# Expert combine with its first weighting on ScalarE, and the next layer's first norm and projection by token ranges

**Trace summary.** The page is one execution under the profiler, slowest core; times in us unless marked ns, Lnnn a source line. Parts: engine busy times, 40 slices in busy tenths (PEclk is TensorE's granted clock), DMA queues, the critical chain, the costliest instruction groups (busy, mean ns, idle before and its releaser), DMA issues. The chain is left out here.

```text
span 1712.1 us, 22739 instructions
## 1 busy us (share of the span) xinstructions
PE 1545.2 (90%) x8581; PEld 972.4 (57%) x8581; DVE 739.5 (43%) x1550; ACT 445.2 (26%) x889; POOL 230.0 (13%) x430
## 2 busy tenths in 40 slices
PE   6899999868889999999589999987788999999994
PEld 3455565557875574455355555645787557445543
DVE  2269733655753150111345983265575325011116
ACT  1311323343322122122141123333432211222212
POOL 0211200024530030000220000002353002000002
PEclk9999999978899999999799999997899998999995
DMA  9359875933134259999441205193233403999964
GB/s 334 131 164 296 257 220 165 343 89 53 28 77 137 99 200 348 374 369 368 162 170 49 91 32 159 54 349 88 39 43 77 138 0 126 379 363 373 359 251 184
DMA packets 122831, 322.63 MB, mean 188 GB/s; under 512 B 19204, under 2 KB 40006, under 8 KB 108918
## 3 DMA queue, kind: packets, MB, share of 16 engines
q1 hardware_dynamic: 90096, 249.19, 43.0%
q0 software_dynamic: 12928, 49.29, 9.1%
q10 hardware_dynamic: 19718, 22.92, 3.8%
HBM read 254.51 MB, written 62.91 MB: 185 GB/s over the span
## 5 line engine op out<-in xcount | busy, mean ns | idle before, releaser
L847 PE MATMUL ps<-hreg,ring 128*128 128x512 f32 x768 | 398.5, 601 | 5.6 <-ACT hreg L1476 5.6
L848 PEld LDWEIGHTS ps<-hreg,ring 128*128 128x128 f32 x768 | 147.1, 192 | 186.2 <-issue 186.2
L1309 PE MATMUL ps<-ring,tok 128*128 128x512 f32 x544 | 236.7, 593 | 4.5 <-ACT tok L1828 4.1
L1309 PEld LDWEIGHTS ps<-ring,tok 128*128 128x128 f32 x544 | 103.1, 190 | 134.8 <-issue 128.7
L848 PE MATMUL ps<-hreg,ring 128*128 128x128 f32 x768 | 148.5, 275 | 0.0
L1324 PE MATMUL ps<-ring,work 128*128 128x512 f32 x272 | 122.4, 592 | 0.0
L847 PEld LDWEIGHTS ps<-hreg,ring 128*128 128x128 f32 x768 | 118.1, 194 | 7.5 <-issue 7.4
L2413 DVE TENSOR_TENSOR work<-work,ps 128x256 f32<-128x256 f32 x34 | 14.3, 422 | 240.5 <-ACT work L1812 240.5
L1961 DVE SCALAR_TENSOR_TENSOR mixA<-cin_reg,small,mixA 128x655 f32<-128x655 f32 x120 | 106.9, 893 | 0.0
L2417 DVE COPY zs<-ps 128x1024 f32<-128x1024 f32 x34 | 41.6, 1225 | 119.9 <-PE ps L1324 119.9
L1975 DVE SCALAR_TENSOR_TENSOR tmp_reg<-mixb_reg,small,tmp_reg 128x642 f32<-128x642 f32 x96 | 84.5, 881 | 0.0
(11 more groups left out here) (394 smaller groups left out, 2510.9 us busy)
## 6 DMA issues: line engine op xcount, KB each, us to landing
ring<-in_w SPq DMA_DIRECT2D x102, 1024.0 KB, 9.2
ring<-in_w_mod SPq DMA_DIRECT2D x23, 2048.0 KB, 11.8
ring<-in_w_in SPq DMA_DIRECT2D x12, 2048.0 KB, 13.8
tok<-xs SPq DMA_DIRECT2D x34, 512.0 KB, 10.5
ys<-zs ACTq DMA_DIRECT2D x34, 512.0 KB, 7.8
xs<-zero POOLq DMA_DIRECT2D x8, 1792.0 KB, 19.7
ys<-zero POOLq DMA_DIRECT2D x8, 1664.0 KB, 18.3
ring<-diag_own SPq DMA_DIRECT2D x80, 128.0 KB, 5.2
```

Source lines behind the costliest of these rows:

```text
L847: mm(o[:, 0:TS], lhs(k), rhs(k)[:, 0:TS], start=k == 0, stop=k == nk - 1)
L848: ins = mm(o[:, TS:T], lhs(k), rhs(k)[:, TS:T], start=k == 0, stop=k == nk - 1)
L1309: ins = mm(bank(2 + q), xgT[q][:, k, :], w, start=k == 0, stop=k == KD - 1)
```

**Timings so far.**

| what | value |
|---|---|
| median of three runs | 1713.59 us (1703.67 to 1718.07) |
| profiled execution | 1713.98 us, span 1712.1 us, mean granted TensorE clock 0.936 |
| busy: PE, DVE, ACT, POOL | 90%, 43%, 26%, 13% |
| combine of layer 0: first gather issued, last gather issued | 835.87, 848.67 us |
| first projection product of layer 1, first result read | 871.87, 883.34 us |
| combine of layer 1: first gather issued, last gather issued | 1672.04, 1685.16 us |

**Task.**

```python
def modulated_norm(x, g, shift, scale):
    return rmsnorm(x, g) * (1 + scale) + shift
...
for l in range(DEPTH):
    sh1, sc1, ga1, sh2, sc2, ga2 = adaln(c, w_mod[l], b_mod[l])
    p = modulated_norm(xs, g_norm1[l], sh1, sc1) @ w_in[l]
    ...
    xs = xs + ga1 * (jnp.concatenate([out_a, out_b, out_c], axis=-1) @ w_out[l])
    # hierarchical_moe: the sum of two experts' outputs per token, each with its weight
    xs = xs + ga2 * hierarchical_moe(modulated_norm(xs, g_norm2[l], sh2, sc2), ...)
y_sample = rmsnorm(xs, g_final)
```

**Modification.** The first weighting (`yg[0]` times `w1_`) moves from VectorE to ScalarE, one chunk ahead of the squares in ScalarE's queue. The squares go into `yg[1]`. The root of the mean square, the norm and the modulation of layer 1 are done first for the 512 sample tokens and then for the 128 prompt tokens, and the first group of its projection runs through all feature tiles for the first range before the second; the last chunk's sums of squares are taken inside it. The first weight piece of layer 1 is issued once the slot is free, before the wait for the gathers. The transposes use the other PSUM half.

```diff
@@ sync
+                ring_load(("in", l, 0))
                 if l:
                     for y in yg_loaded:
                         sp.wait_ge(y.sem, y.at(l, 0))
-                for c_ in range(7):
+                for c_ in range(1, 7):
                     ring_load(("in", l, c_))
@@ tensor
+            def chunk_sums(c_, layer):
+                pe.wait_ge(sq_ready.sem, sq_ready.at(layer, c_ + 1 if c_ + 1 < NCH else KD))
+                for k in range(KD):
+                    ins = mm(ps[:, 2048 + P * c_:2048 + P * (c_ + 1)], ones, yg[1][c_][:, P * k:P * (k + 1)],
+                             start=k == 0, stop=k == KD - 1)
+                if c_ >= NCH - 2:
+                    ins.then_inc(norm_ss.sem, 1)
...
+                def first_gemm(wt):
+                    o = gslot(0)
+                    need(gemm_out[0], 0)
+                    for k in range(KD):
+                        need(h_sample, k + 1)
+                        mm(o[:, 0:TS], wt[:, k, 0:P], hT[:, k, 0:TS], start=k == 0, stop=k == KD - 1)
+                        if k == 1:
+                            chunk_sums(NCH - 1, l)
+                    for k in range(KD):
+                        need(h_ready, k + 1)
+                        ins = mm(o[:, TS:T], wt[:, k, 0:P], hT[:, k, TS:T], start=k == 0, stop=k == KD - 1)
+                    ins.then_inc(gemm_done.sem, 1)
...
+                        if l and g == 0:
+                            first_gemm(wt)
...
                 def next_sums(c_):
...
+                    if c_ + 1 < NCH:
+                        chunk_sums(c_, l + 1)
...
-                        o = 1024 * (c_ % 2) + P * k
+                        o = 1024 * ((c_ + 1) % 2) + P * k
@@ scalar
+                    else:
+                        roots_of(0, TS, 2048, 1)
+                        need(mod_ready, 1)
+                        for k in range(KD):
+                            need(norm_x, k + 1)
+                            modulate(k, 0, TS, 0).then_inc(h_sample.sem, 1)
+                            if k == 3:
+                                roots_of(TS, T, 2048, 2)
+                        for k in range(KD):
+                            need(norm_x, KD + k + 1)
+                            modulate(k, TS, T, 1).then_inc(h_ready.sem, 1)
...
-                if l + 1 < L:
-                    for c_ in range(NCH):
+                w1_ = rt[:, 325:330]
+
+                def scale_first(c_):
+                    need(yg_loaded[c_], 32)
+                    A_(yg[0][c_], yg[0][c_], ACT.Copy, scale=w1_[:, c_:c_ + 1]).then_inc(comb_scaled.sem, 1)
+
+                scale_first(0)
+                for c_ in range(NCH):
+                    if c_ + 1 < NCH:
+                        scale_first(c_ + 1)
+                    if l + 1 < L:
                         need(comb_added, c_ + 1)
-                        A_(yg[0][c_].rearrange("p (k n) -> p k n", k=KD), xT[:, :, tokens(c_)], ACT.Square)\
+                        A_(yg[1][c_].rearrange("p (k n) -> p k n", k=KD), xT[:, :, tokens(c_)], ACT.Square)\
                             .then_inc(sq_ready.sem, 1 if c_ + 1 < NCH else KD + 1 - NCH)
@@ vector
+                    for n, (a, b) in enumerate(((0, TS), (TS, T))):
+                        need(norm_r, n + 1)
+                        for k in range(KD):
+                            norm_one(k, a, b)
...
                 def weigh(c_):
-                    need(yg_loaded[c_], 32)
-                    step(V.tensor_scalar(yg[0][c_], yg[0][c_], w1_[:, c_:c_ + 1], None, ALU.mult))
+                    need(comb_scaled, c_ + 1)
                     V.scalar_tensor_tensor(yg[0][c_], yg[1][c_], w2_[:, c_:c_ + 1], yg[0][c_], ALU.mult, ALU.add)\
                         .then_inc(comb_done.sem, 1)
```

More of the change, by code:

```diff
@@ L77 @@
 PRM_DMAS = 17
-ACT_STEPS, DVE_STEPS, POOL_STEPS = 12, 222, 5 * 30
+ACT_STEPS, DVE_STEPS, POOL_STEPS = 11, 217, 5 * 30
 R_BMOD, R_G1, R_G2, R_CW, R_CB = 0, 48, 56, 64, 126
@@ L420, in build @@
         sq_ready = signal("sq_ready", 2 * KD)
-        norm_ss = signal("norm_ss", 2)
-        norm_r = signal("norm_r", 2)
-        norm_x = signal("norm_x", KD)
+        norm_ss = signal("norm_ss", 3)
+        norm_r = signal("norm_r", 3)
+        norm_log = signal("norm_log", 2)
+        norm_x = signal("norm_x", 2 * KD)
         sq_added = signal("sq_added", 6)
@@ L525, in build @@
         yg_loaded = [signal(f"yg_loaded{c_}", 32) for c_ in range(NCH)]
+        comb_scaled = signal("comb_scaled", NCH)
         comb_done = signal("comb_done", NCH)
+        h_sample = signal("h_sample", KD)
         comb_turned = signal("comb_turned", NCH)
@@ L820, in norm_sums @@
                         if k == KD - 1:
-                            ins.then_inc(norm_ss.sem, 1)
+                            ins.then_inc(norm_ss.sem, 2)
                 if l == 0:
@@ L933, in _ @@
                             ins.then_inc(kc_turned.sem, 1)
+                        if l and g == 0:
+                            first_gemm(wt)
+                            g += 1
+                            continue
                         gemm(g, lambda k: wt[:, k, m * P:(m + 1) * P], lambda k: hT[:, k, :],
@@ L1467, in first_norm, with roots_of @@
                         A_(hT[:, k, :], xT[:, k, :], ACT.Square).then_inc(sq_ready.sem, 1)
[L1468 to L1477, removed]
+                    def roots_of(a, b, lo, done):
+                        need(norm_ss, done)
+                        A_(rst[:, a:b], ps[:, lo + a:lo + b], ACT.Ln, scale=1.0 / D, bias=eps_c)\
+                            .then_inc(norm_log.sem, 2 if b - a == T else 1)
+                        need(norm_log, done)
+                        A_(rst[:, a:b], rst[:, a:b], ACT.Exp, scale=-0.5)\
+                            .then_inc(norm_r.sem, 2 if b - a == T else 1)
@@ new lines, in modulate @@
+                    def modulate(k, a, b, i):
+                        return A_(hT[:, k, a:b], hT[:, k, a:b], ACT.Identity, scale=A[0][:, k, i:i + 1], bias=mod[:, k, i:i + 1])
+                    if l == 0:
+                        roots_of(0, T, 0, 2)
+                        need(mod_ready, 1)
+                        for k in range(KD):
+                            need(norm_x, 2 * k + 2)
+                            modulate(k, 0, TS, 0).then_inc(h_sample.sem, 1)
+                            modulate(k, TS, T, 1).then_inc(h_ready.sem, 1)
+                    else:
+                        roots_of(0, TS, 2048, 1)
+                        need(mod_ready, 1)
+                        for k in range(KD):
+                            need(norm_x, k + 1)
+                            modulate(k, 0, TS, 0).then_inc(h_sample.sem, 1)
+                            if k == 3:
+                                roots_of(TS, T, 2048, 2)
+                        for k in range(KD):
+                            need(norm_x, KD + k + 1)
+                            modulate(k, TS, T, 1).then_inc(h_ready.sem, 1)
@@ L1489, in scaled_tokens @@
                         if k == KD - 1:
-                            need(norm_ss, 2)
+                            need(norm_ss, 3)
                             step(A_(r_col, ps[:, 2048:2048 + NCH], ACT.Ln, scale=1.0 / D, bias=eps_c))
@@ L1905, in mod_copy, with norm_one @@
                     V.tensor_copy(rows_, bank(bnk)).then_inc(mod_copied, 1)
-                def norm_one(k):
-                    V.tensor_tensor(hT[:, k, :], xT[:, k, :], rst, ALU.mult).then_inc(norm_x.sem, 1)
+                def norm_one(k, a=0, b=T):
+                    V.tensor_tensor(hT[:, k, a:b], xT[:, k, a:b], rst[:, a:b], ALU.mult).then_inc(norm_x.sem, 2 if b - a == T else 1)
                 early = 5 if l == 0 else 0
@@ L1913, in _ @@
                         if n == MOD_FIRST - 1:
-                            need(norm_r, 1)
+                            need(norm_r, 2)
                             for k in range(early):
@@ L1930, in _ @@
                     dve.wait_ge(once["cst_loaded"], 80)
-                need(norm_r, 1)
-                for k in range(early, KD):
-                    norm_one(k)
+                    need(norm_r, 2)
+                    for k in range(early, KD):
+                        norm_one(k)
+                else:
+                    for n, (a, b) in enumerate(((0, TS), (TS, T))):
+                        need(norm_r, n + 1)
+                        for k in range(KD):
+                            norm_one(k, a, b)
                 for s in stage:
@@ L2313, in _ @@
                 need(logits, 1)
-                need(norm_r, 2)
+                need(norm_r, 3)
                 step(V.tensor_tensor(lr, ps[:, 2720:2820].rearrange("p (c n) -> p c n", c=NCH), wide(r_col, 20), ALU.mult))
```

**Estimate beforehand.** The prediction took VectorE to pace the combine at the two places changed, with TensorE waiting there. It summed 1713.6 + 6 (boundary) + 3 (last layer) to about 1722 us, 8 times in 10 between 1711 and 1732.

**Effect.** The kernel now needs 0.52% more time.

The changed kernel took 1716.61 us (median of 20 runs, 1710.43 to 1723.94), the kernel before 1708.51 us in 20 runs (1701.2 to 1718.07): 8.1 us more, a ratio of 1.0052 with a 95% interval of 1.0038 to 1.0066. The profiled execution has a span of 1714.9 us.

The account below looks back on a forecast made before the run.

Parts of the forecast that it names:

- this circle: Layer boundary: update 2.15, square 1.06, scale 1.06, second expert 1.28 run in turn, 5.6 us per chunk; 4.5 us lost.
- The early weight piece: Layer boundary: the 2 MB weight load, issued before the gathers, shares the DMA engines with them; 2 to 3 us lost.
- The token ranges: Layer boundary: first product nearer the last update, but the last chunk's sums move into the first group; about 1 us back.
- The boundary: First layer's combine to the next layer's projection: queue order, weight load and token ranges together lose about 6 us.
- The last combine: Last layer: all five scalings stand ahead of the final norms in ScalarE's queue; about 3 us lost.
- The saving after the first output norm: Last layer: two scalings saved on VectorE after the first output norm, leaving about 3 us of loss.
- The delay of that norm: Last layer: the first output norm moves from 1690.08 to about 1694 to 1695 us and holds VectorE.
- the landing of the last gather: Last layer: issued at 1685.16, it lands near 1691 us if it takes as long as the first layer's.
- The prediction's rival: Both combines gain 3 to 4 us, time about 1706 us; no chance of its own given.

**Why the prediction was right, and where its terms were off.**

**The main cause.** The change put the scaling of chunk c+1 into ScalarE's queue behind the square of chunk c-1, which waits for that chunk's update. Update, square, scaling and second expert became one circle of 5.52 us per chunk, with VectorE idle for 2.16 us of it. With the scaling put two chunks ahead, on the same engine and at the same 1.15 us each, the first result of the next layer's projection came 4.0 us sooner (53.63 to 49.61 us after the first gather) and the kernel took 1710.43 us instead of 1716.61. With the weighting put back on VectorE it came 4.0 us sooner as well (49.65), and the kernel took 1712.21 us. It is the order of the queue, not the slower engine. The prediction had named this circle with 5.6 us per step and priced it at 4.5 us. It measured 4.4 us at the projection's first product (40.46 against 36.06 and 36.07) and 4.0 at its first result.

**The early weight piece: mis-sized.** The prediction took 2 to 3 us for a 2 MB load that shares the DMA engines with the gathers. With the piece behind the gathers again, the first product came 1.2 us sooner (39.22 instead of 40.46); with the weighting on VectorE, the early piece put it from 34.96 to 36.07, 1.1 us later. At the first result the same two comparisons give 0.9 and 2.0 us. They part inside the projection's first group, from its first product to its first result: with the piece and without, it took 13.17 and 13.50 us in the first pair, 13.58 and 12.73 in the second, at a mean granted TensorE clock of 0.83 and 0.81, 0.82 and 0.89 (0.50 is its 1.2 GHz level, 1.00 its 2.4 GHz level). The mechanism was there: with the piece early, the gathers took 7.9 to 8.0 us from issue to landing instead of 6.4 with the piece behind them and 5.9 to 6.2 in the kernel before, and the first chunk came 2.8 us later. But the first update waits for the second chunk too, which came only 1.5 us later (1.8 with the weighting on VectorE); the estimate fits the first. The Trainium skill, in "DMA: Bandwidth & Descriptors", section "Queues, rings and completion order", says that each DMA engine goes round the queues that have work, a packet at a time. The trace agrees in that the gathers slowed and did not wait for the whole piece: the piece was issued 1.1 us ahead of the first gather and took 10.7 us to landing, and that gather landed 7.1 us after its own issue, ahead of the piece.

**The token ranges: the gain did not come.** The prediction gave them 1 us back. Alone, they brought the first product from 7.15 to 5.60 us after the last update, but the first result only from 18.62 to 18.33 us after it, and to 47.69 us instead of 47.47 after the first gather. The group grew from 11.47 us (36.00 to 47.47) to 12.73 us, because the last chunk's sums, 1.95 us, moved from the idle time ahead of it into it. It grew by less than these sums in a profile in which the granted clock rose sooner (mean 0.89 over the group, 0.78 before). In the four other profiles with the ranges, at 0.80 to 0.83, the group took 13.17 to 13.58 us and the first result came 18.75 to 19.18 us after the last update, later than in the kernel before. The prediction had seen that the sums move in, and taken too little for them.

**The boundary** was forecast at 6 us and measured 6.16. Up to the first product the parts, added in this order, are: ranges -1.04 (36.00 to 34.96), piece 1.11 (to 36.07), weighting 4.39 (to 40.46). The group adds 1.70 (13.17 instead of 11.47). The total fits more closely than its terms: the piece was too dear, and a gain was counted that did not come.

**The last combine: right mechanism, wrong size.** The prediction had the five scalings stand ahead of the final norms in ScalarE's queue and cost 3 us; it measured 0.9. The mechanism held: the square of the first output norm ran right behind the fifth scaling, 3 us after its input was ready. The saving after the first output norm was as forecast: two weighings of 0.75 us, and from that norm to the last output it took 17.41 us instead of 18.97. The delay of that norm was not: it came 2.45 us later, not 4 to 5. The step that failed was to place the landing of the last gather by its issue time in the kernel before. There it was issued 13.12 us after the first gather, in the changed kernel 11.36 us, and its chunk was taken up 17.67 us after the first, where the prediction's landing near 1691 us meant about 19. From there to the norm it took 2.82 us, where the prediction had left 3 to 4. With the weighting back on VectorE the norm came at 18.13 again, against 18.04 in the kernel before and 20.49 in the changed kernel.

**The total.** Forecast were 8.4 us more (1713.6 to 1722), and 8.1 were measured (1708.51 to 1716.61). In the two stretches the forecast was 9 us and the measured loss 7.1; the other 1.0 us of the medians' difference was not traced. That the totals agree so closely is in part luck. The absolute figure was 5 us too high because the three runs that it started from lay above the median of twenty, 1708.51 us. The prediction's rival, about 1706 us, asked that the weight piece be through before the gathers start and that the squares not hold the scalings. The piece landed 10.7 us after an issue only 1.1 us ahead of the first gather, and the second part needs a queue order that the change does not have. With that order the kernel was level with the one before (ratio 1.0001, 0.9983 to 1.002), not faster.

**What stays open.** From the projection's first result to the last layer's first gather the six profiles took 781.9 to 788.7 us, longest in the kernel before and otherwise without following the edits. Whether some of the boundary's loss is given back there can't be read from one profile each; the medians, 8.1 us apart where the two stretches lost 7.1, do not ask for it. With the scaling two chunks ahead the two stretches still lose 2.7 us against the kernel before, and the whole time does not; its interval (0.9983 to 1.002, some 3 us either way) holds both.

**What to carry to other kernels.**

Before moving an operation to an idle engine, write that engine's queue down in order and look for an entry that waits for the result of the operation's own consumer: here 0.75 us per chunk taken off a busy engine cost 4.0 us over five chunks, and one place further ahead in the queue gave them back. Price a competing load by the chunk that the first dependent step waits for last, not by the first that lands. A sooner start of a group can be worth nothing if work from the idle time ahead moves into it: compare when its result is read.

**What the runs showed of the hardware.**

GpSimd's issue of a gather is held by VectorE, which the prediction had not in its sums. Alone a gather takes 0.93 to 0.98 us to issue. Twenty gathers in the six profiles started after VectorE had begun to add a weighted second expert (two inputs in SBUF) and before it was done. Nineteen of them ended 0.81 to 0.83 us after VectorE's operation did, and the last ran on for 1.18 us, as VectorE had begun to weigh the next chunk; they took up to 1.79 us. In the changed kernel's first layer VectorE ended at 846.00 + 1.28 = 847.28 and the gather at 846.81 + 1.29 = 848.10. In the last layer of the kernel with the scaling two chunks ahead:

```profile
1681.27 1.28 DVE L2496 SCALAR_TENSOR_TENSOR hreg<-dnT,small,hreg 128x1024 f32<-128x1024 f32 x1 [2.06 <-ACT hreg L1894]
1681.57 1.79 POOL L2631 DMA_INDIRECT dnT<-ys,slots  x1 [0.30 <-issue]
```

VectorE ended at 1682.55, the gather at 1683.36, 0.81 us later. The Trainium skill, in "SBUF — State Buffer", section "Who interferes with whom", says that a VectorE instruction with two SBUF inputs contends with a GpSimd instruction that reads SBUF, and that the ports they share are an exclusive lock. These rows agree where VectorE began first: a fixed rest of 0.8 us after VectorE's end. In the other order no hold of VectorE shows: the second-expert operation took 1.28 us throughout, also where it began during a gather's issue.

The weighting on VectorE, with one large input, holds a gather as well. In the first layer of the kernel with the weighting back on VectorE:

```profile
848.61 0.75 DVE L2492 TENSOR_SCALAR hreg<-hreg,small 128x1024 f32<-128x1024 f32 x1 [15.24 <-DMA dnT<-ys,slots]
849.09 1.09 POOL L2628 DMA_INDIRECT hreg<-ys,slots  x1 [0.30 <-issue]
```

VectorE ended at 849.36, the gather at 850.18, again 0.82 us later. So VectorE has fewer operations that hold the gathers when ScalarE weighs. This fits the last gather of the last layer, issued at 13.12 us in the kernel before and 13.15 with the ranges alone, but at 11.3 to 11.5 us in the three kernels that weigh on ScalarE. With the weighting on VectorE and the early piece it was 11.89 us, so when the operations meet matters as well. No run changed this alone, so that the hold makes the sooner issue is argued from these rows and not shown by an edit.

Part of the spread of the whole time arises ahead of the change: the first layer's first gather started between 830.67 and 839.02 us in the six profiles, though no work ahead of it was moved.
